# Two lo pieces of the weight stream moved: between the post norms of the two token tiles, and between score reads and normalisation

**Profiler page.** How to read it: one execution, slowest core, us unless ns; L and a number is a source line. 1 busy time by engine, 2 the same in 40 slices (tenths; PEclk the granted TensorE clock), 3 DMA queues, 4 the chain that set the end, 5 groups by cost and what they waited for, 6 DMA issues and landing times.

```text
span 1799.0 us, 31794 instructions
## 1 busy us (share of the span) xinstructions
PE 1764.0 (98%) x12924; PEld 1631.4 (91%) x12924; DVE 1090.3 (61%) x1457; ACT 920.8 (51%) x1218; POOL 36.3 (2%) x60
## 2 busy tenths in 40 slices
PE   8999999999999999999999999999999999999998
PEld 8999877999999998888899999999989888989997
DVE  6555776655565565666676555755574657676554
ACT  5344565544444345476755444544454566654433
POOL 0000220000000000000000000000000000000000
PEclk9999999999999999999999999999999999999999
DMA  7555523555565545443355555555545443446552
GB/s 307 197 189 193 179 98 137 211 188 199 193 214 202 191 164 195 172 164 138 139 187 179 189 193 202 185 209 188 202 176 177 179 164 98 161 155 216 202 187 94
DMA packets 46689, 324.34 MB, mean 180 GB/s; under 512 B 5392, under 2 KB 5648, under 8 KB 8464
## 3 DMA queue, kind: packets, MB, share of 16 engines
q1 hardware_dynamic: 44208, 315.81, 48.9%
q10 hardware_dynamic: 2400, 7.38, 1.1%
HBM read 322.12 MB, written 1.05 MB: 180 GB/s over the span
## 4 chain that ended last, share of the span: by engine, by line
PE 91%; ACT 4%; DVE 3%; issue 1%; DMA 0%; POOL 0%; ACTq 0%; DVEq 0%; POOLq 0%
PE work L1525 20%; PE work L1527 20%; PE work L1526 20%; PE acc L1527 7%; PE acc L1526 7%; PE acc L1525 7%; PE work L1579 4%; PE acc L1776 2%; DVE lo L1012 1%; PE acc L1758 1%; ACT hi L610 1%; ACT prob L731 1%; PE acc L1768 1%; PE work L1626 0%; PE acc L1635 0%
## 5 line engine op out<-in xcount | busy, mean ns | idle before, releaser
L1012 DVE TENSOR_TENSOR lo<-raw,hi 128x2048 fp32r<-128x2048 f32 x280 | 640.3, 2291 | 345.4 <-ACT hi L610 344.8
L1525 PE MATMUL work<-xT_hi,hi 128*128 128x256 f32 x2656 | 739.0, 278 | 6.9 <-DVE lo L1012 6.8
L1527 PE MATMUL work<-xT_hi,lo 128*128 128x256 f32 x2656 | 734.8, 277 | 0.0
L1526 PE MATMUL work<-xT_lo,hi 128*128 128x256 f32 x2656 | 734.8, 277 | 0.0
L610 ACT ACTIVATE hi<-raw 128x2048 fp32r<-128x2048 f32 x280 | 534.9, 1914 | 387.9 <-PE work L1527 360.8
L1525 PEld LDWEIGHTS work<-xT_hi,hi 128*128 128x128 f32 x2656 | 499.4, 188 | 16.5 <-ACT headT L721 6.1
L1526 PEld LDWEIGHTS work<-xT_lo,hi 128*128 128x128 f32 x2656 | 499.5, 188 | 2.5
L1527 PEld LDWEIGHTS work<-xT_hi,lo 128*128 128x128 f32 x2656 | 499.4, 188 | 0.0
L1527 PE MATMUL acc<-hi,hT_lo 128*128 128x512 f32 x480 | 189.1, 394 | 0.0
L1526 PE MATMUL acc<-lo,hT_hi 128*128 128x512 f32 x480 | 188.2, 392 | 0.0
L1525 PE MATMUL acc<-hi,hT_hi 128*128 128x512 f32 x480 | 186.8, 389 | 0.0
(11 more groups left out here) (278 smaller groups left out, 2036.0 us busy)
## 6 DMA issues: line engine op xcount, KB each, us to landing
raw<-stream SPq DMA_DIRECT2D x298, 1024.0 KB, 4.8
mem_in<-mem ACTq DMA_DIRECT2D x3, 1024.0 KB, 6.4
post<-post ACTq DMA_DIRECT2D x6, 512.0 KB, 3.8
x<-x SPq DMA_DIRECT2D x2, 512.0 KB, 4.4
out<-x SPq DMA_DIRECT2D x4, 256.0 KB, 2.1
alibi<-alibi ACTq DMA_DIRECT2D x1, 768.0 KB, 9.5
params<-l_params SPq DMA_DIRECT2D x2, 328.0 KB, 5.3
params<-b_params SPq DMA_DIRECT2D x1, 534.0 KB, 10.0
```

Source lines behind the costliest of these rows:

```text
L1012: nc.vector.tensor_tensor(lo[:, s, :], raw[:, s, :], hi[:, s, :].bitcast(F32), ALU.subtract).then_inc(lo_ready, 1)
L1525: nc.tensor.matmul(dst, a_hi, b_hi, start=start, stop=False)
L1526: nc.tensor.matmul(dst, a_hi, b_lo, start=False, stop=False)
L1527: return nc.tensor.matmul(dst, a_lo, b_hi, start=False, stop=stop)
```

**Timings so far.**

| | before |
|---|---|
| median of 3 runs | 1806.16 us (1805.4 to 1807.96) |
| profiled execution | 1801.17 us, of which the span from first to last instruction is 1799.0 us |
| mean granted clock of TensorE | 0.995 of full speed |
| TensorE busy | 1764.0 us, 98% of the span, 12924 matmuls |
| VectorE busy | 1090.3 us, 61% |
| ScalarE busy | 920.8 us, 51% |
| GpSimd busy | 36.3 us, 2% |
| HBM read | 322.12 MB, 180 GB/s over the span |

**Reference program.**

```python
h = rms_norm_2(x, ffn1_norm_pre[l])
x = x + 0.5 * rms_norm_2(swiglu_2(h, ffn1_w_in[l], ffn1_w_out[l]), ffn1_norm_post[l])
h = rms_norm_2(x, mix_norm_pre[l])
y = token_mixer(h, mem, ...)
    # in it, among others:
    mkv = rms_norm_2(mem, mem_g) @ w_mem_kv          # 1024 x 1024, K and V of the memory
    u, bg, cg, q, kv, nsa_g, q_mem, merge_g = split(h @ w_in)
    k_cmp = compress(kv[:, :, 0], cmp_pos_k, ck_w1, ck_b1, ck_w2)   # gelu(flat @ w1 + b1) @ w2
    v_cmp = compress(kv[:, :, 1], cmp_pos_v, cv_w1, cv_b1, cv_w2)
    p_m = softmax(q_m @ mem_k * MEM_HEAD_DIM ** -0.5)
    merged = g_conv * (y_conv @ w_br_conv) + g_nsa * (y_nsa @ w_br_nsa) + g_mem * (y_mem @ w_br_mem)
```

**Change tried.** Three edits, the same in both layers. No instruction is added or removed; per layer two hi pieces and three lo pieces change their place.

On ScalarE and on VectorE, at the memory projection, the hi and lo pieces of L_MEM + 1 move from behind both token tiles to the middle of tile 0: behind its post norm (on VectorE its update of x) and ahead of its pre norm. The pieces of L_MEM + 2 move to the same place of tile 1. The pieces of L_MEM + 3 stay.

On VectorE, the lo piece of L_CMP[1] + 2 moves from behind the normalisation of jobs 2 and 3 to between their score reads and their normalisation.

```diff
@@ scalar engine, layers
                 for i in range(TT):
                     post_sums(sec, 0, L_MEM - 1, i)
+                    split_high(sec, L_MEM + 1 + i)
                     x_squares(sec, 0, i)
-                split_high(sec, L_MEM + 1)
-                split_high(sec, L_MEM + 2)
                 load_post(sec, 1)
                 split_high(sec, L_MEM + 3)
@@ vector engine, layers
                 for i in range(TT):
                     post_residual(sec, 0, 2 + 2 * i, 0.5, i, norm_eps[:, i:i + 1])
+                    split_low(sec, L_MEM + 1 + i)
                     x_scaled(sec, 3 + 2 * i, i)
-                split_low(sec, L_MEM + 1)
-                split_low(sec, L_MEM + 2)
                 split_low(sec, L_MEM + 3)
@@ vector engine, step_work
                     elif kind == "cmp":
-                        for half in range(2):
+                        for half in range(k, 2):
                             split_low(sec, L_CMP[k] + half + 2)
@@ vector engine, loop over the pairs
                     for n in pair_of(p):
                         score(sec, n, jobs[n])
+                    if p == 1:
+                        split_low(sec, L_CMP[1] + 2)
                     for n in pair_of(p):
                         normalise(sec, n, jobs[n])
```

**Predicted.** TensorE, with 91% of the chain, was taken as the bound, shortened only by closing its holes. 10.07 us (memory projection) + 7.16 us (compression step) = 17.2 us, so 1806.16 - 17.2 = 1789.0 us, range 1785 to 1797 us.

**Outcome.** Change in run time: -1.1%.

The changed kernel takes 1785.44 us (median of 4 runs, 1781.97 to 1787.69) against 1805.78 us for the kernel before (4 runs): a ratio of 0.9888, interval 0.9869 to 0.9907, or 17 to 24 us less. The forecast was 1789.0 us with a range of 1785 to 1797 us. The forecast lies above all four runs, the median just inside the range. The profiled execution took 1784.11 us with a span of 1781.9 us, 17.1 us shorter than the span before; the sum had said 17.2.

What follows compares the result with a forecast made beforehand.

Steps and rivals of the forecast that it cites:

- the sum: Whole kernel: 10.07 us from the memory projection plus 7.16 us from the compression step, 17.2 us saved.
- the four holes: TensorE's waits for lo pieces before L_MEM + 1 (3.27, 3.26 us) and the third merge unit (2.83 us per layer).
- the four stretches: TensorE, both layers: first memory matmul to transposes, and transposes to transposes around the third merge unit; 17.2 us less forecast.
- The memory part: Memory projection: idle time and slow clock before the transposes vanish, 4.95 us in layer 0 and 5.12 in layer 1.
- forecast order on VectorE and ScalarE: Memory projection: lo piece of L_MEM + 1 runs 670.6 to 672.9 us; tile 1's scaling ends at 681.14, not 677.58.
- the slack at the transposes: Memory projection: tile 1's scaling ends at 681.14 us, its transposes are due at 682.15, 1.01 us to spare.
- the cost of running there: Extra time of a lo piece beside ScalarE's squares: put at 0, at most 1.3 us a piece.
- The compression part: Third merge unit: a 2.83 us hole closes in each layer, plus 1.50 us of slow start in layer 1, 7.16 us.
- the fourth merge unit: Compression step, next possible wait: its lo piece (L_CMP[1] + 3) ends at 808.6 us, TensorE arrives past 810.4.
- clock term: Third merge unit in layer 1: slow start vanishes, 7.03 us against 5.53 in layer 0, 1.50 us saved.
- The carry to the median: Median lies 5.0 us above the profiled execution; carried over unchanged, 1806.16 - 17.2 = 1789.0 us.
- The rival for slower: Memory projection: a late load of L_MEM + 1 holds VectorE's queue, delaying norm and transposes; 1810 us, chance 0.03.

Runs made afterwards that it cites:

- change_third: The changed kernel a third time, as partner of three variants, against the kernel before: 1785.12 us against 1804.7 us, ratio 0.9885.
- change_again: The changed kernel once more, beside kernels with only one part of the change, against the kernel before: 1785.09 us against 1803.4 us, ratio 0.9902.

**Why the prediction was right.**

**The bound.** TensorE's chain was the right view: the four holes named in it gave 10.09 + 7.24 = 17.3 us in the trace, and the span fell by 17.1 us. Over more executions the sum holds too: the four stretches took 49.9 to 53.1 us in four executions of the kernel before, 51.1 us in the mean, and 34.0 us in each of three of the changed kernel.

**The memory part.** The forecast order on VectorE and ScalarE came about step by step, and the one quantity that could have spoiled it, the slack at the transposes, was 1.08 us for a forecast of 1.01. The lo pieces took 2.28 to 2.29 us beside ScalarE's squares, as the pieces do over the whole kernel (2.29 us in the mean, before and after), so the cost of running there, put at 0 and bounded at 1.3 us a piece, is 0. That the slack is real and no larger is shown by the kernel with one more piece.

**The compression part.** The normalisation did not move, the fourth merge unit did not become late. Its clock term, 1.50 us, was taken from the one drop that the first execution showed behind two holes; over ten such holes the mean is 2 x 0.4 x 1.5 = 1.2 us. The term was sized right by luck of that execution.

**The carry to the median.** This was the weak step. The sum put the profiled execution at 1783.9 us, and it took 1784.11. But the forecast then added 5.0 us, the distance from the profiled execution to the median in the kernel before, unchanged; in the changed kernel that distance is 1785.44 - 1784.11 = 1.3 us. This accounts for the 3.6 us by which the forecast of the time is too high.

The medians fell by 20.3, 18.3 and 19.6 us in three jobs, each interval holding 17.2 us and each middle above it. The 1 to 3 us beyond the sum are not in the four stretches, whose mean gives 17.1 us. That executions differ in what the clock costs there is borne out, but it explains no surplus. What the traces show to differ is the first block, which ends before any edit. TensorE begins that block's second feed-forward network at the same time in the two executions of the first pair, and 3.5 us later in another of the changed kernel (before, after, change_third):

```profile
305.07 4.01 PE L1579 MATMUL work<-xT_hi,hi 128*128 128x256 f32 x32 [0.37 <-ACT xT_hi L641]
...
305.07 3.88 PE L1579 MATMUL work<-xT_hi,hi 128*128 128x256 f32 x32 [0.36 <-ACT xT_hi L641]
...
308.60 3.89 PE L1579 MATMUL work<-xT_hi,hi 128*128 128x256 f32 x32 [0.37 <-ACT xT_hi L641]
```

Over all thirteen traces it begins between 303.65 and 308.75 us. So it is luck that the two spans differ by almost exactly the sum, and a median of a few runs can be moved by some us. Whether this made the surplus is not shown, since most of the timed runs have no trace.

**The rival for slower.** Its load was never near late, and nothing was seen of it; a late load was not tried.

**What to carry to other kernels.**

Where an in-order engine makes operands for the bound engine and also works off a long chain of its own, look for the place in the chain where it waits, and put the operand there; then work out what the last link of the chain now has to spare, since that is the price. A hole in TensorE's work is worth its length and, in those executions in which the clock falls behind it, some 1.5 us more. Move only the piece that is waited for: the second one gave nothing and took slack from the transposes.

**What the runs showed of the chip that was not expected.**

The slow start behind a hole is not all or nothing by place: behind 3.26 us it came in 10 of 10 cases, behind 2.8 us in 4 of 10, behind 1.02 us in neither layer. It is not tied to holes of 3 us either. In the first block, outside the change, TensorE waits twice for a lo part (mix_lo); these two waits, one in the kernel before and one in the changed kernel, were followed by a slow start (waits, then the windows behind them):

```profile
276.74 1.77 PE L1776 MATMUL acc<-probT,memv 128*64 128x256 f32 x8 [2.07 <-DVE mix_lo L1191]
...
276.74:282.74 6.00, 6.00 (x23) 4.29 (x24) 3.63 (x3) 4.50 (x5) 0.00 (x0) 0.72 0.54 175
...
290.12 0.47 PE L1525 MATMUL acc<-hi,mix_hi 128*128 128x512 f32 x1 [2.00 <-DVE mix_lo L1320]
...
290.12:296.12 6.00, 6.00 (x19) 4.82 (x20) 2.27 (x1) 0.00 (x0) 0.00 (x0) 0.72 0.77 295
```

Over the thirteen traces there are 20 such waits of 1.99 to 2.07 us, and the clock fell behind 8 of them, as often as behind the holes of 2.8 us. Behind the four waits of 1.02 to 1.12 us, two of them in the first block, it never fell. Holes of different length stand at different places here, so length and place are not told apart, and what decides a single case stays open.

With the granted clock at 1.00, matmuls of 256 columns follow one another at 0.113 us in most stretches and at 0.118 us in some. In the feed-forward network at the kernel's start the same kernel ran at one spacing in one execution and at the other in another. The windows of that stretch in two executions of the changed kernel, the first change_again, the second change_third (matmuls begun in brackets, clock third from the end):

```profile
25.00:182.00 157.00, 157.00 (x1166) 148.14 (x1165) 90.80 (x66) 70.42 (x56) 0.70 (x1) 1.00 0.56 199
...
25.00:182.00 157.00, 157.00 (x1130) 147.95 (x1129) 88.62 (x65) 68.83 (x55) 0.71 (x1) 1.00 0.55 193
```

No wait and no lower clock stand in either, but the second gets 3% less done and reaches the end of that network 4.4 us later (186.72 against 182.31). This is most of the 4.8 us by which the two spans differ (1786.3 and 1781.5 us) and not far below the smaller part of the change (6.1 us); its cause is open. So two profiled spans of this kernel can differ by some 5 us without any edit, while the stretches around the edits took 10.91 and 6.09 us in all three executions of the changed kernel, to 0.01 us.
